# Fourth mixer: softplus by |z| with ScalarE's steps in a row; third mixer: one gate tile beside the query norm, the search's end beside the first block's attention

### Which function is being tuned?

```python
def dsa_mixer(cq, k, v, kidx, widx, q_norm_g, w_uq, w_qidx, kidx_norm_g, kidx_norm_b):
    cqn = rmsnorm(cq, q_norm_g)
    q = (cqn @ w_uq).reshape(bsz, seq, ATTN_HEADS, ATTN_HEAD_DIM)      # 4 heads of 128
    qi = (cqn @ w_qidx).reshape(bsz, seq, IDX_HEADS, IDX_HEAD_DIM)     # 8 heads of 64
    ki = layernorm(kidx, kidx_norm_g, kidx_norm_b)
    ...                                       # per block of 128 queries:
    rel = jax.nn.relu(jnp.einsum('bthd,bsd->bths', qib, ki))
    score = jnp.einsum('bth,bths->bts', wb, rel)
    score = jnp.where(causal[None], score, -jnp.inf)
    _, sel = lax.top_k(score, topk)           # topk = 256
    ...                                       # softmax attention of q over the selected keys

def stick_breaking_attention(q, k, v):        # 8 heads of 64, blocks of 128 queries
    z = jnp.einsum('bqhd,bkhd->bhqk', qb, kb) * scale
    mask = s_idx[None, :] < t_idx[:, None]
    log_beta = jax.nn.log_sigmoid(z)
    log_keep = jnp.where(mask, jax.nn.log_sigmoid(-z), 0.0)
    after = lax.cumsum(log_keep, axis=3, reverse=True) - log_keep
    att = jnp.where(mask, jnp.exp(log_beta + after), 0.0)
    out = jnp.einsum('bhqk,bkhd->bqhd', att, vb)
```

### What does the change do?

- Fourth mixer: VectorE copies the scores out of the bank instead of ScalarE; ScalarE takes |z| and then exp(-|z|) and log(1 + .), with no VectorE step in between; VectorE adds max(z, 0) in one instruction. The cap is gone.
- Third mixer: one gate tile (two units, eight dense steps) is moved ahead of the two query projections, and is called for (`DSA_FILL`) on all engines between the norms and the transposes.
- Third mixer: the search has 88 dense steps instead of 92; settling is cut into four parts, each followed by a round of block 0's attention and one dense step. Blocks 0 and 1 are masked before the search. The four parts write their comparison results to other scratch.

```diff
@@ -377,9 +377,10 @@
         self.token_tiles("tok", "h1", "w_in", G0, 256, 0)
         self.token_tiles("tok", "h1", "w_in", G0 + QR + AD, NTOK - QR, 1)
         self.channel_tile("dk", "h1", "w_in", G0 + QR, 0)
+        self.gate_tiles(1, "w_in", gates[18:19], (4, 5))
         self.channel_tile("dqi", "cq", "w_qidx", 0, 0, kt=2, ncol=512)
         self.channel_tile("dq", "cq", "w_uq", 0, 0, kt=2, ncol=512)
-        self.gate_tiles(1, "w_in", gates[18:], (4, 5))
+        self.gate_tiles(1, "w_in", gates[19:], (4, 5))
         for g in range(4):
             self.branch_tiles(1, g, 0, "w_branch0", 4)
         for g in range(4):
@@ -1852,7 +1853,7 @@
     e.dma_start(channels(k.io["y_first1"]), k.mlstm.y).then_inc(*k.landing("stored_mlstm"))
 
 
-DSA_TOK, DSA_Q = ("dk", (0, 1)), ("dq", (3, 1))
+DSA_TOK, DSA_FILL, DSA_Q = ("dk", (0, 1)), 8, ("dq", (3, 1))
 
 
 def score_chunks(b):
@@ -1868,25 +1869,30 @@
 
 SEARCHED = range(TOPK // P, NB)
 BY_VECTOR_SEARCH, BY_SCALAR_SEARCH = (7, 5, 3), (6, 4, 2)
-SEARCH_STEPS = [92 * (i + 1) // 32 - 92 * i // 32 for i in range(32)]
+SEARCH_STEPS = [88 * (i + 1) // 32 - 88 * i // 32 for i in range(32)]
+SETTLE_PARTS = 4
 SELECT_PARTS = 6
 
 
 def dsa_order():
 
 
-    order, attention = [], []
+    order = [("chosen", b) for b in range(SEARCHED[0])]
     for bit, dense in zip(range(31, -1, -1), SEARCH_STEPS):
         order += [("bit", bit), ("dense", dense)]
-    order.append(("settle",))
-    for b in range(NB):
-        for part in range(SELECT_PARTS if b in SEARCHED else 0):
+    attention = attend_rounds(0)
+    for part in range(SETTLE_PARTS):
+        order.append(("settle", part))
+        order += [("attend",) + x for x in attention.pop(0)]
+        order.append(("dense", 1))
+    for b in range(1, SEARCHED[0]):
+        attention += attend_rounds(b)
+    for b in SEARCHED:
+        for part in range(SELECT_PARTS):
             order.append(("select", b, part))
             if attention:
                 order += [("attend",) + x for x in attention.pop(0)]
             order.append(("dense", 1))
-        if b not in SEARCHED:
-            order.append(("chosen", b))
         for x in attention:
             order += [("attend",) + y for y in x]
         attention = attend_rounds(b)
@@ -1902,6 +1908,7 @@
     s = k.dsa
     k.ring.numbers = range(4)
     yield DSA_TOK
+    yield DSA_FILL
     for j in range(2):
         for g in range(2):
             view, before = k.ring.take(("d_cq", j, g), ("d_scalar", "cq", j, g))
@@ -2105,7 +2115,7 @@
         elif what == "bit":
             dve_dsa_bit(k, e, x[0])
         elif what == "settle":
-            dve_dsa_settle(k, e)
+            dve_dsa_settle(k, e, x[0])
         elif what == "select":
             dve_dsa_select(k, e, *x)
         elif what == "chosen":
@@ -2185,33 +2195,37 @@
     op.then_inc(*k.up("d_search", "tried", bit))
-def dve_dsa_settle(k, e):
...
+def dve_dsa_settle(k, e, part):
+    if part == 0:
+        e.wait_ge(*k.at("d_search", "tried", 0))
+        e.tensor_scalar(s.over, s.bits, 31, 1, ALU.arith_shift_right, ALU.bitwise_or).then_inc(*k.up("d_search", "way"))
+        e.wait_ge(*k.at("d_search", "way"))
+        e.tensor_tensor(s.next, s.bits, s.over, ALU.add).then_inc(*k.up("d_search", "next", 0))
+    elif part < 3:
+        above = s.next.bitcast(F32)
+        e.wait_ge(*k.at("d_search", "next", 0))
+        for b in SEARCHED[0:3] if part == 1 else SEARCHED[3:]:
+            col = slice(b, b + 1)
+            if b > SEARCHED[1]:
+                e.wait_ge(*k.at("d_search", "above", b - 2))
+            scratch = (s.rank, s.equal)[b % 2]
+            e.tensor_scalar(scratch[:, 0:(b + 1) * P], s.score[b], above[:, col], 0.0, ALU.is_lt, ALU.add,
+                            accum_out=s.below[:, col]).then_inc(*k.up("d_search", "above", b))
+    else:
+        e.wait_ge(*k.at("d_search", "above", NB - 1))
+        e.tensor_tensor(s.next, s.below, s.most_exact, ALU.is_le).then_inc(*k.up("d_search", "met"))
...
+        e.tensor_tensor(s.least, s.least, s.below, ALU.mult).then_inc(*k.up("d_search", "least"))
...
@@ -2257,7 +2272,6 @@
 STICK = [(b, j) for b in range(NB) for j in range(b, -1, -1)]
 STICK_ROUNDS = [{part: n for n, part in steps} for steps in weave(len(STICK), 5, lambda n: 5)]
 STICK_STEPS = [40 * (i + 1) // len(STICK_ROUNDS) - 40 * i // len(STICK_ROUNDS) for i in range(len(STICK_ROUNDS))]
-STICK_CAP = 30.0
 PARS = range(2)
 
 
@@ -2285,7 +2299,7 @@
         if 0 in steps:
             n = steps[0]
             b, j = STICK[n]
-            views = two_banks(k, e, ("s_z", n), ("s_scalar", "z", n))
+            views = two_banks(k, e, ("s_z", n), ("s_vector", "z", n))
             for g in range(4):
                 for par in PARS:
                     e0 = BD * par
@@ -2326,14 +2340,15 @@
         if 1 in steps:
             n = steps[1]
             for par in PARS:
-                if n >= 4:
-                    e.wait_ge(*k.at("s_vector", "A", n - 4, par))
-                e.wait_ge(*k.at("s_tensor", "z", n, par))
-                e.activation(s.z[:, n % 4, par], k.bank("s_z", n, par), ACT.Copy).then_inc(*k.up("s_scalar", "z", n, par))
+                lg = s.lg[:, n % 2, par]
+                if n >= 2:
+                    e.wait_ge(*k.at("s_vector", "sp", n - 2, par))
+                e.wait_ge(*k.at("s_vector", "z", n, par))
+                e.activation(lg, s.z[:, n % 4, par], ACT.Abs).then_inc(*k.up("s_scalar", "abs", n, par))
             for par in PARS:
                 lg = s.lg[:, n % 2, par]
-                e.wait_ge(*k.at("s_vector", "capped", n, par))
-                e.activation(lg, lg, ACT.Exp).then_inc(*k.up("s_scalar", "exp", n, par))
+                e.wait_ge(*k.at("s_scalar", "abs", n, par))
+                e.activation(lg, lg, ACT.Exp, scale=-1.0).then_inc(*k.up("s_scalar", "exp", n, par))
             for par in PARS:
                 lg = s.lg[:, n % 2, par]
                 e.wait_ge(*k.at("s_scalar", "exp", n, par))
@@ -2354,6 +2369,7 @@
 
 
 def dve_stick(k, e):
+
     s = k.stick
     yield STICK_IN
     e.wait_ge(*k.at("x_middle_out"))
@@ -2361,19 +2377,18 @@
         if 1 in steps:
             n = steps[1]
             for par in PARS:
-                if n >= 2:
-                    e.wait_ge(*k.at("s_vector", "sp", n - 2, par))
-                e.wait_ge(*k.at("s_scalar", "z", n, par))
-                e.tensor_scalar(s.lg[:, n % 2, par], s.z[:, n % 4, par], STICK_CAP, None, ALU.min).then_inc(
-                    *k.up("s_vector", "capped", n, par))
+                if n >= 4:
+                    e.wait_ge(*k.at("s_vector", "A", n - 4, par))
+                e.wait_ge(*k.at("s_tensor", "z", n, par))
+                e.tensor_copy(s.z[:, n % 4, par], k.bank("s_z", n, par)).then_inc(*k.up("s_vector", "z", n, par))
         if 2 in steps:
             n = steps[2]
             for par in PARS:
                 if n >= 2:
                     e.wait_ge(*k.at("s_pool", "low", n - 2, par))
                 e.wait_ge(*k.at("s_scalar", "log", n, par))
-                e.tensor_tensor(s.sp[:, n % 2, par], s.z[:, n % 4, par], s.lg[:, n % 2, par], ALU.max).then_inc(
-                    *k.up("s_vector", "sp", n, par))
+                e.scalar_tensor_tensor(out=s.sp[:, n % 2, par], in0=s.z[:, n % 4, par], scalar=0.0, in1=s.lg[:, n % 2, par],
+                                       op0=ALU.max, op1=ALU.add).then_inc(*k.up("s_vector", "sp", n, par))
         if 3 in steps:
             n = steps[3]
             for par in PARS:
```

More of the change, by code:

```diff
@@ new lines, in dve_dsa_settle @@
+    if part == 0:
[16 more added lines that the diff above has]
+        e.tensor_tensor(s.next, s.below, s.most_exact, ALU.is_le).then_inc(*k.up("d_search", "met"))
+        e.wait_ge(*k.at("d_search", "met"))
+        e.tensor_tensor(s.over, s.over, s.next, ALU.mult).then_inc(*k.up("d_search", "up"))
+        e.wait_ge(*k.at("d_search", "up"))
+        e.tensor_tensor(s.bits, s.bits, s.over, ALU.add).then_inc(*k.up("d_search", "exact"))
+        e.wait_ge(*k.at("d_search", "exact"))
+        e.tensor_scalar(s.over, s.bits, EXPONENT, None, ALU.bitwise_and).then_inc(*k.up("d_search", "exponent"))
+        e.wait_ge(*k.at("d_search", "exponent"))
+        e.tensor_scalar(s.below, s.over.bitcast(F32), 0.0, None, ALU.is_gt).then_inc(*k.up("d_search", "normal"))
+        e.wait_ge(*k.at("d_search", "normal"))
+        e.tensor_tensor(s.least, s.least, s.below, ALU.mult).then_inc(*k.up("d_search", "least"))
```

### Where does the old version spend its time?

The page is one execution under the profiler, slowest core; times in us unless marked ns, Lnnn a source line. Parts: engine busy times, 40 slices in busy tenths (PEclk is TensorE's granted clock), DMA queues, the critical chain, the costliest instruction groups (busy, mean ns, idle before and its releaser), DMA issues.

```text
span 3038.9 us, 48286 instructions
## 1 busy us (share of the span) xinstructions
PE 2783.0 (92%) x20208; PEld 1536.1 (51%) x20438; DVE 1478.1 (49%) x2420; ACT 1162.4 (38%) x2091; POOL 1065.4 (35%) x934
## 2 busy tenths in 40 slices
PE   7899997998998989999888998999999999997997
PEld 3554464574445634445545454554444677673443
DVE  8851514314984433131477564773347455554212
ACT  4223313436883354242577432222235212325221
POOL 3203311111120037523577434778322112322661
PEclk9899998998998999999999999999999999998999
DMA  3632110020130154313000211222022112116322
GB/s 137 117 90 99 69 46 32 32 84 14 57 104 32 56 197 161 114 45 111 19 25 19 73 49 45 77 77 97 22 80 83 47 37 89 34 37 241 112 91 83
DMA packets 122458, 230.56 MB, mean 76 GB/s; under 512 B 15936, under 2 KB 37056, under 8 KB 122240
## 3 DMA queue, kind: packets, MB, share of 16 engines
q1 hardware_dynamic: 101504, 189.70, 19.1%
q10 hardware_dynamic: 20736, 37.76, 3.4%
HBM read 162.79 MB, written 63.44 MB: 74 GB/s over the span
## 4 chain that ended last, share of the span: by engine, by line
PE 56%; DVE 7%; ACT 6%; POOL 3%; issue 2%; DMA 1%; SPq 0%; DVEq 0%; POOLq 0%; ACTq 0%
PE bank L600 39%; DVE arena L2367 1%; PE bank L603 1%; PE bank L3000 1%; PE bank L1958 1%; DVE arena L2375 1%; ACT arena L2346 1%; PE bank L2993 1%; PE bank L1940 1%; PE bank L2531 1%; PE bank L2521 1%; PE bank L2983 1%; PE bank L560 1%; POOL arena L631 1%; DVE arena L3602 1%
## 5 line engine op out<-in xcount | busy, mean ns | idle before, releaser
L600 PE MATMUL bank<-arena 128*128 128x512 bf16 (+1 forms) x7803 | 1771.1, 384 | 69.6 <-ACT arena L657 16.5
L600 PEld LDWEIGHTS bank<-arena 128*128 128x128 bf16 (+2 forms) x8016 | 781.9, 99 | 1035.5 <-issue 97.6
L631 POOL TENSOR_TENSOR arena<-arena 128x512 bf16<-128x512 f32 (+2 forms) x364 | 489.0, 1366 | 1140.1 <-ACT arena L622 1139.9
L657 ACT ACTIVATE arena<-bank 128x512 f32<-128x512 f32 x144 | 85.4, 593 | 487.2 <-PE bank L600 479.0
L622 ACT ACTIVATE arena<-arena 128x512 bf16<-128x512 f32 (+2 forms) x364 | 204.7, 613 | 3.8 <-DMA arena<-in_dense 3.3
L2367 DVE TENSOR_SCALAR arena<-arena 128x512 f32<-128x512 f32 x72 | 58.5, 842 | 139.7 <-ACT arena L2332 139.4
L603 PE MATMUL bank<-arena 128*128 128x256 bf16 (+1 forms) x1152 | 121.8, 269 | 0.0
L852 DVE SCALAR_TENSOR_TENSOR arena<-arena,bank 128x512 f32<-128x512 f32 x80 | 54.4, 685 | 128.1 <-PE bank L600 105.1
L603 PEld LDWEIGHTS bank<-arena 128*128 128x128 bf16 x1152 | 110.4, 98 | 11.3
L882 POOL TENSOR_TENSOR arena<-arena 128x512 f32<-128x512 f32 x64 | 80.9, 1266 | 60.0 <-DVE arena L850 44.6
L1460 DVE TENSOR_TENSOR arena<-arena 128x16 f32<-128x16 f32 (+9 forms) x182 | 97.0, 533 | 6.4
(11 more groups left out here) (401 smaller groups left out, 3850.7 us busy)
## 6 DMA issues: line engine op xcount, KB each, us to landing
arena<-in_dense SPq DMA_DIRECT2D x356, 256.0 KB, 2.8
gates_first<-arena ACTq DMA_DIRECT2D x72, 256.0 KB, 2.0
arena<-gates_first SPq DMA_DIRECT2D x36, 512.0 KB, 5.2
gates_second<-arena ACTq DMA_DIRECT2D x72, 256.0 KB, 2.0
arena<-gates_second SPq DMA_DIRECT2D x36, 512.0 KB, 4.6
arena<-in_xT SPq DMA_DIRECT2D x16, 512.0 KB, 4.5
y_first<-arena SPq DMA_DIRECT2D x2, 2048.0 KB, 8.4
arena<-y_first SPq DMA_DIRECT2D x8, 512.0 KB, 6.4
```

Source lines behind the costliest of these rows:

```text
L600: op = e.matmul(out, w[:, a, own, u.m0:u.m0 + u.mw], k.operand(u.src, b, kk, u.n), start=kk + n == 0, stop=kk == u.kt - 1 and n == 2)
L631: e.tensor_tensor(w[:, 1, ks, :], k.staged(t, half), w[:, 0, ks, :], ALU.subtract).then_inc(*k.up("weight_low", i, half))
L657: e.activation(k.gate_out[:, slot, :], ps, ACT.Copy).then_inc(*done)
```

### How long did it take before?

| | us |
|---|---|
| median of 3 runs | 3039.21 (3035.36 to 3047.3) |
| the profiled execution | 3040.16, span 3038.9 |
| TensorE busy with matmuls | 2783.0 (92%) |
| VectorE busy | 1478.1 (49%) |
| ScalarE busy | 1162.4 (38%) |
| GpSimd busy | 1065.4 (35%) |

### What was predicted before the run?

TensorE was taken to bound most of the kernel, with gains only where it idles or runs at a low clock. Terms of minus 20, 11 and 4 us sum to minus 35, less some given back: 3008 us, range 2990 to 3027.

### What happened to the run time?

The edit saved 1.0% of the run time.

The changed kernel takes 3009.55 us (median; 3006.18 to 3011.15) against 3039.32 us: ratio 0.9897, 95% interval 0.9875 to 0.9919, about 30 us. The profiled execution, the fastest of the four, has a span of 3004.9 us, 34.0 less than before.

The account below looks back on a forecast made before the run.

Parts of the forecast that it names:

- the two smaller terms: Query norm's gate tile, minus 11 us, and the search's end, minus 4 us net.
- Fourth mixer, forecast minus 20 us: Fourth mixer: removing VectorE's cap frees at most 36 us over 36 blocks; TensorE and GpSimd take half back: minus 20.
- Gate tile at the query norm, forecast minus 11 us: Query norm: 48 matmuls fill TensorE's 9.28 us wait for VectorE: minus 9 for the gap, minus 2 for the clock.
- Search's end, forecast minus 4 us: Search's end: overlapping attention with settling shortens VectorE's path some 6 us; four fewer dense steps idle TensorE: minus 4 net.
- The discount of 4 us on a sum of 35: Whole kernel: some taken off the summed minus 35 us, since balanced engines give back part.
- The way to slower: Fourth mixer: VectorE, emptying score banks, limits at 6.5 us a round: plus 30, minus 10 elsewhere, about 3059 us; slower 0.05.

### Why was the prediction right?

The forecast was 3008 us (2990 to 3027), the measurement 3009.55 us. The main cause is the one forecast: in the fourth mixer ScalarE's row of copy, exponential and logarithm had a VectorE step (the cap at 30) in its middle, and ScalarE stood idle for it 27.9 us in a stage of 233 us. The change takes that step out, and the stage lasts 214.7 us; with this part alone the kernel took 3020.77 us against 3040.56. That the total came within 2 us is in part luck: the two smaller terms were off by about 3 us each, in opposite directions.

- **Fourth mixer, forecast minus 20 us: right, its size by luck.** Alone it is worth 20 us. That most of it is the wait and not the work was shown by leaving the cap in and only doing it so early that ScalarE had other work meanwhile: 13 us of the 20 came back. The forecast put at most 36 us of cap on the path and let TensorE and GpSimd, with 4.7 and 4.3 us of work in a round of 5.7, take half of it back. The measured wait is 27.9 us. A full round of TensorE is 5.25 us; the 4.7 spreads its work over all 40 rounds, and the first and last rounds and those of diagonal blocks hold fewer matmuls. At 4.7 us TensorE would have let nearly the whole gain through, so the half was not worked out, and that it gave 20 is luck. That ScalarE no longer sets the pace is shown: taking a further 37 us of work off it left the stage at 214.6 us. TensorE's 191 us of work and its 23 us of waiting, 20.5 of them for GpSimd, fill the stage.
- **Gate tile at the query norm, forecast minus 11 us: too much by a quarter.** The gap of 9.28 us is filled, and the transposes behind it run at the full clock, as said. But the tile was "taken from a later place", and that was taken to cost nothing there. TensorE has eight dense steps fewer before the merge and waits 6.1 us for GpSimd at its first norm, where it waited 1.7. Alone this part gave 8 us (3032.25 against 3040.56 us; 5 to 11 by the interval).
- **Search's end, forecast minus 4 us: too little.** Six us were to come from VectorE's shorter path and two to be lost, because the search "is held by VectorE as well, so TensorE idles a little more". That step failed. TensorE was busy 41.79 of 42 us late in the search, and 42.00 after the change: its own dense steps held the search too, as ScalarE waited for dense units to end, and emptied their banks and split weights, while VectorE waited for its counts. With four dense steps fewer, VectorE's waits for these counts fell from 6.7 to 1.9 us, and the search ends 3.3 us earlier. On top of that, the settling no longer leaves TensorE idle: it is busy 10.1 of the 13 us from 902 on, and was 5.6. Alone this part gave 7 us (3033.23 against 3040.56 us; 4 to 9 by the interval).
- **The discount of 4 us on a sum of 35: right in size, its reason not shown.** The three parts alone give 20, 8 and 7 us, 35 together; the whole gives about 30. The interval of the whole (0.8 to 1.2%, 25 to 38 us) does not tell 30 from 35, so it is not shown that the parts take anything back from one another.
- **The way to slower did not come.** VectorE was to become the limit, at 6.5 us a round, by emptying the banks. It is busy 156 us in the stage after the change (3.9 us a round), 164 before, as the cap that it lost was dearer than the copy that it gained (58.5 and 46.1 us for 72 of each).

### What carries over to other kernels?

When an engine that paces a stage has a step of another engine in the middle of its row, count the wait of the row and not the busy shares: ScalarE was busy only three quarters of the stage that it paced. Such a wait can be removed by doing the whole row on one engine, or partly by ordering other work into it. What it returns ends at the next engine's own round. That round is estimated from the engine's work in one full round (5.25 us here), not from its busy time spread over all rounds (4.7 us), and what it waits for elsewhere comes on top. Work that fills a gap is taken from somewhere: look at what it covered there before counting the gap as gained.

### What did the runs show of the hardware?

- After its 9.28 us of idleness TensorE ran 16 transposes in 3.64 us at a granted clock of 0.50, and without the gap in 1.92 us at 1.00: the clock's lower level against the upper. The Trainium skill, "TensorE: Matmul & The Clock Gate", Part 1, describes these as 1.2 and 2.4 GHz, with throttled as the default; the trace agrees on the two levels.
- VectorE's cap, one and the same instruction with float32 operands in SBUF on both sides, took between 0.41 and 1.42 us, while VectorE's copy out of a bank took 0.67 to 0.69 us each of 72 times. GpSimd's mask of the second exponentials took 0.63 to 0.64 us in the kernel before, 0.63 to 1.04 with the cap done early, and 0.63 to 1.08 in the changed kernel, which has no cap; so the cap is not the only cause of such a spread. The Trainium skill, "SBUF — State Buffer", section on the two separate sides, says that VectorE and GpSimd share a pair of ports as an exclusive lock, and which operations take it. The spread fits that; no run here isolates it.
- The low clock moved as well as vanished: from 915 to 925 us the granted clock rose from 0.50 to 1.00, but from 925 to 960 us it fell from 0.97 to 0.90, where block 1's attention now runs from 921 to 934 us without dense steps between its rounds.
